# Split all eight blocks of x first, then square and sum them, in the opening stage of a one-core transformer program

## What was changed

ScalarE's loop over the blocks is cut in two: first eight high parts, then eight squares. VectorE's loop is cut in the same way: first eight low parts, then eight sums. Instructions, waits and buffers are the same.

```diff
             for k in range(KT):
                 act.wait_ge(x_in_sem[k], 16)
                 early_hi(act, 0, k, GAIN[0])
+            for k in range(KT):
                 if k >= 2:
                     act.wait_ge(acc_ready, k - 1)
                 act.activation(xsq[k % 2], x[:, k], ACT.Square).then_inc(xsq_ready, 1)
...
             dve.wait_ge(acc_zero, 1)
             for k in range(KT):
                 early_lo(dve, 0, k, GAIN[0])
+            for k in range(KT):
                 sum_dve(dve, At(k))
             dve.wait_ge(mats_in_sem, 16)
             clear_acc(dve, 0)
```

## The computation

```python
def rmsnorm(x, gain):
    xf = x.astype(jnp.float32)
    y = xf * lax.rsqrt(jnp.mean(xf * xf, axis=-1, keepdims=True) + EPS)
    return (y * gain.astype(jnp.float32)).astype(x.dtype)

def first_block(x, norm_gains, sb_w_qkv, ...):
    ...
    for layer in range(DEPTH):
        h = rmsnorm(x, norm_gains[layer, 0])
        if layer % N_MIXERS == 0:
            x = x + stick_breaking_mixer(h, sb_w_qkv[j], ...)   # begins with h @ w_qkv
        ...
```

## Where the time went without the edit

| | |
|---|---|
| time, median of 3 runs | 1957.07 us (1951.75 to 1958.22) |
| time of the profiled execution | 1954.33 us |
| its span in the trace | 1952.5 us |
| busy: PE / DVE / ACT / POOL | 1851.7 / 1029.2 / 868.4 / 880.5 us |
| shares of the chain that ended last: PE / DVE / ACT / issue | 79% / 9% / 7% / 4% |
| opening stage, 5 to 20 us: PE / DVE / ACT busy | 11.2 / 11.8 / 11.5 us |

### Profiler output for the unedited kernel

One profiled execution on the slowest core, in us unless ns is written; L12 is line 12 of the kernel. 1 busy time (PEld: TensorE's weight loads), 2 busy tenths in 40 slices (PEclk: granted clock), 3 DMA queues, 4 the chain that ended last, 5 costly groups with the idle time before them and its releaser, 6 DMA issues.

```text
span 1952.5 us, 26502 instructions
## 1 busy us (share of the span) xinstructions
PE 1851.7 (95%) x8630; PEld 1450.3 (74%) x8630; DVE 1029.2 (53%) x1699; ACT 868.4 (44%) x1371; POOL 880.5 (45%) x1064
## 2 busy tenths in 40 slices
PE   7999989999999999999899999999899989899988
PEld 5666657887888788888788787888676657676756
DVE  5677646611652577677666216624535655535561
ACT  6667634411432355565444213323444544444441
POOL 3323246655666333433237556665443316543323
PEclk9999989999999999999999999999999999999989
DMA  4121114533443321212144334422222112222212
GB/s 152 56 64 54 54 55 161 163 97 106 162 140 97 94 68 55 65 54 66 44 152 163 108 107 147 164 91 86 72 75 64 55 43 87 67 74 66 65 44 76
DMA packets 49660, 176.37 MB, mean 90 GB/s; under 512 B 5648, under 2 KB 5776, under 8 KB 49568
## 3 DMA queue, kind: packets, MB, share of 16 engines
q1 hardware_dynamic: 42368, 148.99, 24.7%
q10 hardware_dynamic: 7200, 26.22, 3.9%
HBM read 173.08 MB, written 2.10 MB: 90 GB/s over the span
## 4 chain that ended last, share of the span: by engine, by line
PE 79%; DVE 9%; ACT 7%; issue 4%; POOL 1%; DMA 0%; DVEq 0%; ACTq 0%; SPq 0%; POOLq 0%
PE ps_g L236 22%; PE ps_g L240 22%; PE ps_g L243 21%; PE ps_zt L938 2%; PE ps_s L1502 1%; ACT w_hi L208 1%; PE ps_zt L1557 1%; PE ps_o L494 1%; PE ps_o L966 1%; PE ps_o L1572 1%; PE ps_zt L484 1%; PE ps_s L385 1%; DVE scr L1124 1%; ACT scr L393 1%; PE ps_zt L476 1%
## 5 line engine op out<-in xcount | busy, mean ns | idle before, releaser
L216 POOL TENSOR_TENSOR w_lo<-raw,w_hi 128x256 fp32r<-128x256 f32 x936 | 768.9, 852 | 879.8 <-ACT w_hi L208 879.0
L208 ACT ACTIVATE w_hi<-raw 128x1024 fp32r<-128x1024 f32 x274 | 288.9, 1054 | 375.4 <-PE ps_g L243 362.1
L236 PE MATMUL ps_g<-h_hi,w_hi 128*128 128x512 f32 x1240 | 351.0, 413 | 22.5 <-ACT h_hi L270 8.0
L240 PE MATMUL ps_g<-h_lo,w_hi 128*128 128x512 f32 x1240 | 327.8, 395 | 0.8 <-DVE h_lo L275 0.8
L243 PE MATMUL ps_g<-h_hi,w_lo 128*128 128x512 f32 x1240 | 324.6, 392 | 0.3 <-DVE w_lo L224 0.3
L236 PEld LDWEIGHTS ps_g<-h_hi,w_hi 128*128 128x128 f32 x1240 | 226.6, 191 | 91.6 <-issue 41.2
L240 PEld LDWEIGHTS ps_g<-h_lo,w_hi 128*128 128x128 f32 x1240 | 236.1, 190 | 53.7 <-DVE h_lo L275 2.1
L243 PEld LDWEIGHTS ps_g<-h_hi,w_lo 128*128 128x128 f32 x1240 | 235.1, 190 | 50.8 <-DVE w_lo L224 0.7
L236 PE MATMUL ps_g<-a_hi,w_hi 128*128 128x512 f32 x920 | 250.1, 407 | 19.0 <-DVE scr L1739 4.5
L240 PE MATMUL ps_g<-a_lo,w_hi 128*128 128x512 f32 x920 | 238.8, 394 | 0.0
L243 PE MATMUL ps_g<-a_hi,w_lo 128*128 128x512 f32 x920 | 237.1, 392 | 0.0
(11 more groups left out here) (199 smaller groups left out, 2058.9 us busy)
## 6 DMA issues: line engine op xcount, KB each, us to landing
raw<-weights SPq DMA_DIRECT2D x274, 512.0 KB, 3.5
scr<-ada_weights ACTq DMA_DIRECT2D x48, 512.0 KB, 4.2
x<-x_tiles SPq DMA_DIRECT2D x8, 256.0 KB, 4.9
y<-x SPq DMA_DIRECT2D x8, 256.0 KB, 3.2
scr<-csil_dram ACTq DMA_DIRECT2D x2, 512.0 KB, 5.3
lvmask<-level_masks SPq DMA_DIRECT2D x1, 512.0 KB, 8.5
mats<-squares SPq DMA_DIRECT2D x1, 448.0 KB, 6.2
vecs<-vectors SPq DMA_DIRECT2D x1, 95.5 KB, 2.0
```

What stands on the lines that cost most here:

```text
L208: nc.scalar.activation(w_hi[:, t.rep % 2], raw[:, raw_slot(t)], ACT.Copy).then_inc(whi_ready, 1)
L216: ins = nc.gpsimd.tensor_tensor(w_lo[:, t.rep % 2, ks], raw[:, raw_slot(t), ks], w_hi[:, t.rep % 2, ks].bitcast(F32), ALU.subtract)
L236: nc.tensor.matmul(bank[:], w_hi[:, t.rep % 2, kk], rhs(k)[0], start=(first and n == 0), stop=False)
L240: nc.tensor.matmul(bank[:], w_hi[:, t.rep % 2, kk], rhs(k)[1], start=False, stop=False)
```

## Measured

Change in run time: +0.17%.

| | before | changed |
|---|---|---|
| time, median | 1956.06 us (15 runs) | 1959.48 us (15 runs) |
| ratio to before, 95% interval | | 1.0017, 1.0010 to 1.0024 |
| span in the trace | 1952.5 us | 1955.6 us |
| first high part of x starts | 5.77 us | 6.21 us |

The account below looks back on a forecast made before the run. VectorE was taken to bound the first 20 us of 1952, with only the order of its passes changed. The terms summed to -0.1 to +0.5 us, nothing in 1957, so 1957 us was predicted, range 1952.5 to 1960.5.

Parts of the forecast that it names:

- Low parts done near 7.5 us behind the first high part: VectorE, opening stage: eight low parts run first, so the last ends near 13.3 us instead of 17.8.
- the predicted way to slower: GpSimd's collision with VectorE over low parts and sums: twelve passes at 0.6 us, 7 us; over 0.3% slower, chance 0.06.
- Sums 0.71 us apart: VectorE: eight sums in a row, 0.68 us each, end at 19.0 us, where the last ended at 18.36 before.
- TensorE done with the first tile near 17 us, two us early: TensorE, opening stage: earlier low parts let it finish the first weight tile near 17 us, two us early.
- TensorE's two us turn into a wait: TensorE waits for VectorE's whole sum, so the norm's product starts near 19.1 us instead of 19.24.
- Second tile later, absorbed: Second tile's high part moves to about 18.3 us, its low part ends near 22 to 23; 0.69 us idle absorbs most.
- Size: Whole kernel: -0.1 to +0.5 us, so no measurable change, 1957 us, range 1952.5 to 1960.5.
- the likeliest case: Whole kernel: time stays within 0.3% of before, chance 0.88.

Follow-up runs that it names:

- second series: The changed kernel as it is, run again beside three other kernels on one chip; ratio to the kernel before 1.0009 (1.0001 to 1.0018).

## Afterwards

### Why the prediction of no change was wrong

The main cause, outright: the change lets TensorE finish the first weight tile early and leaves the sum of squares as one unbroken chain that ends late. TensorE then idles for it, 4.25 us in one trace and 3.13 in another, its granted clock falls from 1.00 to 0.50 (2.4 to 1.2 GHz) in the wait or shortly behind it, and products of the norm and of the second tile run slow. From the norm's product to the end of the second tile's first half took 3.99 us before, 6.86 and 5.67 us in two traces of the changed kernel, and 4.01 us in the changed kernel with 16 extra products in the wait. The measured ratio was 1.0017 (1.0010 to 1.0024), in a second series 1.0009 (1.0001 to 1.0018). The stage itself came out 2.75 and 1.56 us longer, up to the first statistic (the product that sums the squares of the first tile's output).

- **Low parts done near 7.5 us behind the first high part: right.** The prediction had them done at 13.3 us with the first high part at 5.77; the trace has 13.94 with it at 6.21, so 7.73 us instead of 7.5. VectorE's passes took up to 1.31 us while GpSimd worked beside the first of them, and nowhere else, so the predicted way to slower, a collision over all passes that costs 7 us, did not come.
- **Sums 0.71 us apart: mis-sized.** They came 0.79 us apart. In the kernel before, sums alternate with low parts, and the next pass starts 0.08 us before the last one ends (12.63 + 0.68 = 13.31, next at 13.23); in a chain each starts 0.10 us after it. The sum ended 1.3 us later than before, counted from the first high part, not 0.6 later. With the sums taken in turn into two buffers, a pass that needn't wait for the one before it followed after 0.61 us. The Trainium skill, "VectorE: DVE Perf Modes", section "The DRAIN you can't avoid", says of the flush behind a pass: "A next op that is not held starts earlier". These passes agree: 0.61 us apart, at 0.68 to 0.69 us each.
- **TensorE done with the first tile near 17 us, two us early: mis-sized.** It ended at 16.01 us in the first trace of the changed kernel, 3.7 us earlier than before as counted from the first high part, and at 16.77 us in the second, 2.6 us earlier. The sum ended 13.90 us behind the first high part in both, so the two waits differ by what TensorE did ahead of them: the last four products of the first tile's first half took 1.35 us in the one and 1.91 in the other, the next four 1.07 and 1.66. The wait was 4.25 and 3.13 us where two had been predicted.
- **"TensorE's two us turn into a wait": the step that failed.** It priced the wait at nothing, since the norm's product would start at the same time. The start did move by only 0.74 us, which is the mis-sized sum. But the wait had an effect on the work behind it: with the clock at 0.50 the products took 2.87 us more in the first trace and 1.68 in the second; 0.86 us of either was absorbed, by the 0.69 us that TensorE idled ahead of the statistic before and 0.17 us of overlap. 0.74 + 2.87 - 0.86 = 2.75 and 0.73 + 1.68 - 0.86 = 1.55, which is the shift measured. The late start comes through in full: with the wait filled, the norm's product started 1.02 us later than before and the statistic 1.01. So the clock made 2.01 of the 2.75 us in the first trace and 0.82 of 1.56 in the second. The Trainium skill, "TensorE: Matmul & The Clock Gate", Part 1 on the clock gate, says that the default state is throttled and activity releases it, and that the ratio is either half or full. All three traces with such a wait (4.25 and 3.13 us, and 3.04 with the sums in two buffers) agree with the half level: over stretches of 1 us the clock read 0.50 at the lowest in each.
- **Second tile later, absorbed: right, in part by luck.** Its low part ended at 22.98 us, as predicted between 22 and 23, but its high part came 0.35 us later than predicted, counted from the first high part, and GpSimd's passes took 2.77 us instead of 3.50. TensorE reached it only at 25.95, at the lower clock; with the wait filled and the clock at 1.00 it was still in time (22.79 us, reached at 23.22). Only with the sums cut to one column did TensorE wait for it, 0.41 us.
- **Size.** The measured median lies within the range and within 0.3%, as the likeliest case said, because the range was the scatter of the runs, 8 us; the direction, no change, is what the interval excludes.

What stays open: how the time divides between the later start and the clock in a mean execution. The fall of the clock struck at two different points in two traces, and the ratio with the wait filled, 1.0004 (0.9996 to 1.0013), is not apart from that of the changed kernel. That the clock is the greater part rests on the traces, clearly in the first and narrowly in the second.

### What to carry to other kernels

Before splitting an interleaved loop into two, ask what the second loop's result releases: here the first loop's output was needed early, but the second one's sum released the next product, and it became a chain that pays for each wait on its own result (0.79 us a step in place of 0.60). And a wait on TensorE isn't free merely because the work behind it starts at the old time: look at the granted clock in the stretches behind the wait, and price the next few microseconds at half rate as one of the cases.

### What the runs showed of the hardware

The clock did not fall at one point of the wait. After 4.25 us of idling it was down before the norm's product began (2.05 us for its two matmuls); after 3.13 us the norm's product still ran at full rate (1.10 us) and the fall came behind it, with TensorE at work again. In either case it cost the products behind the wait.

Nor does the same wait always cost the clock. Far behind the opening stage, in code that was not changed, TensorE waits 2 us for the new x. In the kernel before, the eight products behind this wait took 2.11 us; in the second trace of the changed kernel they took 3.66, with a granted clock of 0.66 over 1175 to 1180 us. First the kernel before, then the changed one:

```profile
1173.41 2.11 PE L236 MATMUL ps_g<-h_hi,w_hi 128*128 128x512 f32 x8 [2.03 <-DVE x L331]
```

```profile
1174.90 3.66 PE L236 MATMUL ps_g<-h_hi,w_hi 128*128 128x512 f32 x8 [2.00 <-DVE x L331]
```

The granted clock in the trace can also be read too well at the start. In the second trace of the changed kernel the stretch from 10 to 14 us shows 1.00, yet four products took 1.91 us there, just what four (L240, at 22.52 us) took later at a shown 0.50. In the first trace the same four took 1.35 us. First the second trace, then the first:

```profile
11.58 1.91 PE L243 MATMUL ps_g<-h_hi,w_lo 128*128 128x512 f32 x4
```

```profile
11.94 1.35 PE L243 MATMUL ps_g<-h_hi,w_lo 128*128 128x512 f32 x4
```

So where the first stretches of a program are priced, the duration of a product is the safer row. Here it also set the wait: the trace whose products sped up earlier ended the first tile earlier and waited longer for the sum.
